# The last down product of a layer by token tiles, its weights split once, and half of its layer norm's moments on ScalarE

## The diff under test

The last chunk's eight weight slabs are loaded and split once, into eight places of their own (`last_w`) in memory that the MLP no longer uses, and serve both halves. The ring of four goes on to the next layer's first slabs (`place_free`).

Half 0 is computed as before. Half 1 runs tile by tile: for tile 4 both column halves with all four blocks f, then tile 5, and so on. VectorE takes the two sums of a tile (`sum_tile`) between passes of the first half's normalization. The passes are split into `center` and `spread_out`, which no longer stand in pairs.

The mean and the sum of squares of tiles 2 to 7 come from ScalarE (`moments`: a copy of the tile with the sum as accumulator, a one-column step for minus the mean, a square of the centred tile with the sum as accumulator). Tiles 0 and 1 keep the statistics on VectorE. Tile 7's moments in the first layer are placed in the second layer's program, behind the splitting of tiles 0 to 3.

The output is stored in two column halves, one by ScalarE, one by SP. At the layer boundary each of TensorE's first four transposes waits for its own bank's sum, no longer for four sums at once.

```diff
-    for _ in range(2):
-        for f in range(4):
-            for col in range(2):
-                yield "down", f, col
+    for f in range(4):
+        for col in range(2):
+            yield "down", f, col
...
 def last_place(n):
-    half, col, t = n // 8, n // 4 % 2, n % 4
-    return col, 4 * half + t, 4 * col + t
+    if n < 8:
+        col, t = divmod(n, 4)
+        return col, t, n
+    t, col = divmod(n - 8, 2)
+    return col, 4 + t, 4 * col + t
+
+def bank_summed(bank):
+    return SUMS * LAST + 8 + 2 * (bank % 4) + bank // 4 + 1
...
+        def place_free(engine, S, prev, n):
+            if n >= SLAB_LAST + 4:
+                engine.wait_ge(S["w_lo"], SLAB_LAST)
+            elif n >= SLAB_LAST:
+                engine.wait_ge(S["u_lo"], OPERANDS * LAST)
+            elif n >= RING:
+                done, value = RELEASE[n - RING]
+                engine.wait_ge(S[done], value)
+            elif prev:
+                done, value = RELEASE[SLAB_LAST + n - RING]
+                engine.wait_ge(prev[done], value)
...
+            if l == DEPTH - 1:
+                for t in range(TILES):
+                    sp.wait_ge(S["ln_done"], TILES + t + 1)
+                    sp.dma_start(out[0, P * t:P * t + P, W:2 * W], x[:, t, W:2 * W]).then_inc(stored, 16)
...
-                    if t == 0:
-                        pe.wait_ge(prev["d_sum"], SUMS * LAST + 12)
+            def sums_taken(n):
+                if l and n < 4:
+                    pe.wait_ge(prev["d_sum"], bank_summed(n))
...
+                pe.wait_ge(S["u_lo"], OPERANDS * LAST + 4)
+                for f in range(4):
+                    for col in range(2):
+                        pe.wait_ge(S["w_lo"], SLAB_LAST + 2 * f + col + 1)
+                        for b in range(4):
+                            if f == 0:
+                                pe.wait_ge(S["d_sum"], SUMS * (LAST - 1) + 4 * (6 if col == 0 else 5) + b + 1)
+                            last_product(0, b, col, f)
+                pe.wait_ge(S["u_lo"], OPERANDS * LAST + 8)
+                for b in range(4):
+                    for col in range(2):
+                        pe.wait_ge(S["d_sum"], SUMS * LAST + 4 * col + b + 1)
+                        for f in range(4):
+                            last_product(1, b, col, f)
...
+            def moments(l, S, t):
+                n, c = 6 * l + t - 2, slice(t - 2, t - 1)
+                act.wait_ge(S["d_sum"], SUMS * LAST + (4 + t + 1 if t < 4 else 8 + 2 * (t - 4) + 2))
+                if n:
+                    act.wait_ge(spread, n)
+                nc.scalar.activation(spare[:], x[:, t, :], ACT.Copy, accum_out=total[:, c]).then_inc(centered, 1)
+                act.wait_ge(centered, 2 * n + 1)
+                nc.scalar.activation(minus_mean[:, c], total[:, c], ACT.Copy, scale=-1.0 / D_MODEL).then_inc(centered, 1)
+                act.wait_ge(centered, 2 * n + 2)
+                nc.scalar.activation(spare[:], x[:, t, :], ACT.Square, bias=minus_mean[:, c],
+                                     accum_out=spread2[:, c]).then_inc(spread, 1)
...
                 split_hi(xhi, 0, range(8))
+                moments(l - 1, prev, TILES - 1)
                 for t in range(4, TILES):
...
-                if half == 0:
-                    weights_hi(range(SLAB_LAST, SLAB_LAST + 2))
-            weights_hi(range(SLAB_LAST + 2, N_SLABS))
+                weights_hi(range(SLAB_LAST + 4 * half, SLAB_LAST + 4 * half + 4))
+            for t in range(2, TILES - 1):
+                moments(l, S, t)
             if l == DEPTH - 1:
+                moments(l, S, TILES - 1)
                 for t in range(TILES):
                     act.wait_ge(S["ln_done"], TILES + t + 1)
-                    act.dma_start(out[0, P * t:P * t + P, :], x[:, t, :]).then_inc(stored, 16)
+                    act.dma_start(out[0, P * t:P * t + P, 0:W], x[:, t, 0:W]).then_inc(stored, 16)
...
+            def center(t):
+                if t >= 2:
+                    dve.wait_ge(spread, 6 * l + t - 1)
+                mean, op = (mv[:, t, 0:1], ALU.subtract) if t < 2 else (minus_mean[:, t - 2:t - 1], ALU.add)
+                ins = v_.scalar_tensor_tensor(out=x[:, t, :], in0=x[:, t, :], scalar=mean, in1=gain[:], op0=op, op1=ALU.mult)
...
+            center(0)
+            center(1)
+            center(2)
+            sum_tile(4)
+            center(3)
+            then(v_.tensor_scalar(ms[:, 2:4], spread2[:, 0:2], 1.0 / D_MODEL, LN_EPS, ALU.mult, ALU.add))
+            rsqrt(ms[:, 0:4], 4, rs1[:, 0:4], rs2[:, 0:4], rsi)
+            spread_out(0)
+            sum_tile(5)
+            spread_out(1)
+            spread_out(2)
+            sum_tile(6)
+            spread_out(3)
+            center(4)
+            center(5)
+            sum_tile(7)
 
             def finish():
-                dve.wait_ge(S["d_sum"], SUMS * LAST + 16)
+                center(6)
+                center(7)
+                then(v_.tensor_scalar(ms[:, 0:4], spread2[:, 2:6], 1.0 / D_MODEL, LN_EPS, ALU.mult, ALU.add))
+                rsqrt(ms[:, 0:4], 4, rs1[:, 0:4], rs2[:, 0:4], rsi)
                 for t in range(4, TILES):
-                    for col in range(2):
-                        statistics(t, col)
-                norm(4, 32)
+                    spread_out(t)
```

More of the change, by code:

```diff
@@ L152 @@
 SLAB_UP0 = SLABS.index(("up", 0, 0))
-SLAB_LAST = N_SLABS - 2 * KT
+SLAB_LAST = N_SLABS - KT
 def slab_up(c):
@@ L537, in build @@
         last_lo = tensor("last_lo", [P, 4, SEQ], F32R, R2)
+        last_w = [tensor(f"last_w{m}", [P, 2, W], F32R, (V0 if m < 4 else R2 + 48 * SEQ) + 8 * W * (m % 4)) for m in range(8)]
+        spare = tensor("spare", [P, D_MODEL], F32, R2 + 16 * SEQ)
         gain = tensor("gain", [P, D_MODEL], F32, R2 + 4 * TILES * N_ABC)
@@ L825, in gpsimd_layer @@
                     pool.wait_ge(w_loaded[slot], 16 * (turn_ + 1))
[L826 to L831, removed]
+                place_free(pool, S, l and prev, n)
                 if n in BY_SCALAR:
@@ L849, in tensor_layer, with turn_stream @@
             mm = nc.tensor.matmul
-            def turn_stream(cols, base, tiles=range(TILES), before=lambda t: None):
+            def turn_stream(cols, base, tiles=range(TILES), before=lambda t: None, bank_free=lambda n: None):
                 for t in tiles:
@@ new lines, in last_product @@
+            def last_product(half, b, col, f):
+                bank = 4 * col + b
+                tok = slice(W * half + P * b, W * half + P * b + P)
+                hi, lo = last_hi[half][:, f, P * b:P * b + P], last_lo[:, f, tok]
+                w_hi, w_lo = last_w[2 * f + col][:, 0], last_w[2 * f + col][:, 1]
+                mm(ps[:, bank, :], hi, w_hi, start=(f == 0), stop=False)
+                mm(ps[:, bank, :], hi, w_lo, start=False, stop=False)
+                last = mm(ps[:, bank, :], lo, w_hi, start=False, stop=(f == 3))
+                if f == 3:
+                    last.then_inc(S["d_ready"], 1)
@@ L1982, in add_common, with sum_last, sum_tile, spread_out @@
                 then_next_but_one(v_.tensor_tensor(xs, xs, common[:, t % 4], ALU.add))
[L1984 to L1993 removed]
+            def sum_last(n):
+                col, t, bank = last_place(n)
+                dve.wait_ge(S["d_ready"], SUMS * LAST + n + 1)
+                xs = x_at(t, col)
+                v_.tensor_tensor(xs, xs, ps[:, bank, :], ALU.add).then_inc(S["d_sum"], 1)
+            def sum_tile(t):
+                sum_last(8 + 2 * (t - 4))
+                sum_last(8 + 2 * (t - 4) + 1)
+            def center(t):
[3 more added lines that the diff above has]
+                ins = v_.scalar_tensor_tensor(out=x[:, t, :], in0=x[:, t, :], scalar=mean, in1=gain[:], op0=op, op1=ALU.mult)
+                steps[0] += 1
+                ins.then_inc(S["chain"], 1)
+            def spread_out(t):
+                xs = x[:, t, :]
+                v_.scalar_tensor_tensor(out=xs, in0=xs, scalar=rs1[:, t % 4:t % 4 + 1], in1=shift[:],
+                                        op0=ALU.mult, op1=ALU.add).then_inc(S["ln_done"], 1)
             for c in range(LAST):
```

93 lines of the change are left out of this document (35 added, 58 removed).

## The program it belongs to

```python
for l in range(DEPTH):                                   # DEPTH = 2
    proj = jnp.einsum('btd,dp->btp', x, w_in[l])         # P_IN = 2596 columns
    # ... four attention groups A, B, C, D on columns of proj ...
    mix = jnp.concatenate([o_a, o_b, o_c, o_d], axis=-1)
    x = layer_norm(DEEPNORM_ALPHA * x + jnp.einsum('btm,md->btd', mix, w_out[l]), ln_g[l, 0], ln_b[l, 0])
    hid = jnp.square(jax.nn.relu(jnp.einsum('btd,df->btf', x, w_up[l])))     # D_FF = 4096
    x = layer_norm(DEEPNORM_ALPHA * x + jnp.einsum('btf,fd->btd', hid, w_down[l]), ln_g[l, 1], ln_b[l, 1])
```

## The kernel as it stood

| | us |
|---|---|
| median of three runs | 2806.63 |
| profiled execution | 2810.08 |
| its span | 2808.3 |
| busy in the span: PE / DVE / ACT / POOL | 2697.7 / 1670.5 / 976.7 / 1283.9 |
| first layer's last products on TensorE | 1345.1 to 1390.0 |
| second projection of the second layer starts | 1427.03 |
| second layer's last products on TensorE | 2738.9 to 2783.7 |
| VectorE's last instruction ends | 2804.89 |

### Profiler output for the unedited kernel

The page is one execution under the profiler, slowest core; times in us unless marked ns, Lnnn a source line. Parts: engine busy times, 40 slices in busy tenths (PEclk is TensorE's granted clock), DMA queues, the critical chain, the costliest instruction groups (busy, mean ns, idle before and its releaser), DMA issues.

```text
span 2808.3 us, 36228 instructions
## 1 busy us (share of the span) xinstructions
PE 2697.7 (96%) x12768; PEld 2111.0 (75%) x12768; DVE 1670.5 (59%) x3364; ACT 976.7 (35%) x2011; POOL 1283.9 (46%) x1186
## 2 busy tenths in 40 slices
PE   8999999999999999999989999999999999999996
PEld 7788557668788888888777875676787888888885
DVE  3787776635644445544959867766364534345549
ACT  2466444442222212222225655443322222212231
POOL 5433700015665556665555345001156566556562
PEclk9999899999999999999999989999999999999998
DMA  5312334523310111110342132355323111111102
GB/s 153 86 48 56 70 80 90 130 106 94 117 45 20 60 61 61 57 44 27 96 135 55 46 80 47 76 109 117 113 90 106 57 32 32 60 60 60 57 19 101
DMA packets 98570, 207.41 MB, mean 74 GB/s; under 512 B 14138, under 2 KB 23290, under 8 KB 98106
## 3 DMA queue, kind: packets, MB, share of 16 engines
q1 hardware_dynamic: 88952, 177.68, 23.4%
q10 hardware_dynamic: 9440, 27.43, 2.7%
HBM read 142.24 MB, written 8.61 MB: 54 GB/s over the span
## 4 chain that ended last, share of the span: by engine, by line
PE 84%; DVE 10%; DMA 2%; issue 1%; SPq 1%; ACT 1%; ACTq 0%; POOL 0%; DVEq 0%
PE ps L1202 8%; PE ps L1203 8%; PE ps L1204 8%; PE ps L1089 8%; PE ps L1227 7%; PE ps L1226 7%; PE ps L1228 6%; PE ps L882 4%; PE ps L884 4%; PE ps L883 4%; PE ps L1137 2%; PE ps L1135 2%; PE ps L1136 2%; DVE x L1905 1%; PE ps L1031 1%
## 5 line engine op out<-in xcount | busy, mean ns | idle before, releaser
L838 POOL TENSOR_TENSOR wlo<-wraw,whi 128x512 fp32r<-128x512 f32 (+2 forms) x368 | 491.2, 1335 | 249.1 <-ACT whi L1287 227.2
L836 POOL CAST whi<-wraw 128x512 fp32r<-128x512 f32 (+2 forms) x272 | 184.0, 676 | 737.9 <-DMA wraw<-in_w_out 295.1
L1202 PE MATMUL ps<-xhi,whi 128*128 128x512 f32 x1024 | 406.7, 397 | 3.5 <-DVE xlo L1555 3.5
L1203 PE MATMUL ps<-xlo,whi 128*128 128x512 f32 x1024 | 406.6, 397 | 0.0
L1204 PE MATMUL ps<-xhi,wlo 128*128 128x512 f32 x1024 | 406.4, 397 | 0.0
L1976 DVE TENSOR_TENSOR common<-common,ps 128x512 f32<-128x512 f32 x104 | 69.6, 687 | 458.1 <-PE ps L1228 457.6
L1227 PE MATMUL ps<-wlo,op_hi 128*128 128x512 f32 x784 | 311.4, 397 | 0.0
L1226 PE MATMUL ps<-whi,op_hi 128*128 128x512 f32 x784 | 309.4, 395 | 0.0
L1228 PE MATMUL ps<-whi,op_lo 128*128 128x512 f32 x784 | 308.4, 393 | 0.0
L1423 ACT ACTIVATE probT<-ps 128x512 f32<-128x512 f32 (+2 forms) x456 | 204.8, 456 | 251.8 <-PE ps L1060 78.6
L838 POOL TENSOR_TENSOR wlo<-down_raw,whi 128x512 fp32r<-128x512 f32 x168 | 226.0, 1349 | 98.7 <-ACT whi L1287 92.0
(11 more groups left out here) (234 smaller groups left out, 5481.8 us busy)
## 6 DMA issues: line engine op xcount, KB each, us to landing
wraw<-in_w_up SPq DMA_DIRECT2D x144, 256.0 KB, 3.0
down_raw<-in_w_down SPq DMA_DIRECT2D x112, 256.0 KB, 3.6
wraw<-in_w_in SPq DMA_DIRECT2D x80, 256.0 KB, 2.7
slot<-q_part SPq DMA_DIRECT2D x72, 256.0 KB
slot<-k_part SPq DMA_DIRECT2D x72, 256.0 KB
wraw<-in_w_out SPq DMA_DIRECT2D x64, 256.0 KB, 2.8
wraw<-in_w_down SPq DMA_DIRECT2D x32, 256.0 KB, 2.6
slot<-q_part SPq DMA_DIRECT2D x48, 128.0 KB
```

Source lines behind the costliest of these rows:

```text
L838: nc.gpsimd.tensor_tensor(wlo[j][:, 0:w], loaded, whi[j][:, 0:w].bitcast(F32), ALU.subtract).then_inc(S["w_lo"], 1)
L1202: mm(ps[:, b, :], wh, xhi[:, k, tok], start=(k == 0), stop=False)
L1203: mm(ps[:, b, :], wh, xlo[:, k, tok], start=False, stop=False)
```

## Timing with the edit

Change in run time: -0.76%.

The changed kernel takes 2786.35 us (median of 4 runs, 2784.55 to 2790.88) beside 2806.99 for the kernel before on the same chip, a ratio of 0.9924 (95% interval 0.9911 to 0.9937). Two later sessions gave 0.9928 (0.9914 to 0.9941) and 0.9913 (0.9897 to 0.9929). The forecast was 2787.7, in a range of 2783 to 2796. The profiled execution took 2785.81 us, 24.3 less than that of before, and its chain has

The account below looks back on a forecast made before the run. TensorE carries 84% of the chain of waits, VectorE 10%, at layer boundary and end. Gains 10.7 + 8.2 = 18.9 us from the profiled 2810.1 give 2791.2; runs' median lies 3.5 lower: 2787.7, range 2783 to 2796.

Parts of the forecast that it names:

- (1): Half 1's sums, tile by tile between normalization passes: VectorE's list of work ends 0.7 us behind TensorE.
- (2): Moments on ScalarE: 2.8 us per tile, tiles 2 to 6 done before VectorE centers them, tile 7 without cover.
- (3): The kernel's end: last pass 8.9 us earlier, gain with stores 8.2 us, between bounds of 6.3 and 8.8.
- (4): Layer boundary: second normalization beside the first projection, second projection 9.5 to 11.8 us earlier, 10.7 taken.
- (5): Second loading and splitting of the last weights, said to have cost nothing; next layer's earlier splitting 0 to -0.3 us.
- (a): Rival: stores bound the end, the tail gives 6.3 us or less, time 2789.6 us and above; chance 10%.
- (b): Rival: ScalarE becomes the line, at 4.5 us per tile's moments the gain is 14.4 us, time 2792; chance 7%.
- (c): Rival: boundary gain lost, second projection waits for weights or saves; the tail alone would give 2798 us; chance 5%.
- (d): Rival: slower, moments delay saves and transposes' splitting; break-even at 5.9 us per moment, 2819 us at 7; chance 3%.

Follow-up runs that it names:

- experiment 4: The changed kernel with the moments of tiles 2 to 7 taken back to VectorE as statistics; 2802.65 us, ratio 0.9977 to the kernel before.
- experiment 12: The changed kernel with TensorE's layer-two waits filled by useless matmuls, tile 7's last-layer statistics on VectorE, stores from one queue; 2786.51 us, ratio 0.9918.
- experiment 11: The changed kernel with each tile's store as one of 512 KB from ScalarE's queue; 2786.47 us (one run).
- experiment 3: The changed kernel with six useless 128x512 subtractions on GpSimd in the last layer, from the end of the first pass on; 2791.51 us (one run).
- experiment 9: The changed kernel with twelve useless matmuls in TensorE's waits before the first two projections of layer two; 2785.91 us, ratio 0.9921.

## Afterwards

### Why the prediction was right, step by step

The boundary and the end, in us (second and fourth stretch), of one profile each, the change of three:

| kernel | boundary | end | sum |
|---|---|---|---|
| before | 81.94 | 51.79 | 133.7 |
| single splitting alone | 78.02 | 48.81 | 126.8 |
| and tile order, halved stores | 78.25 | 49.14 | 127.4 |
| and interleaving, statistics on VectorE | 80.49 | 49.22 | 129.7 |
| and moments on ScalarE (the change) | 71.68, 69.78, 69.76 | 42.93, 42.95, 42.94 | 114.6, 112.7, 112.7 |

(1) Sums beside TensorE: the list was right. Counted from the first sum, tiles 4 and 5 were summed at 11.3 and 17.2 us, forecast 11.6 and 17.8; VectorE ended 0.7 us behind TensorE, as said. But the list doesn't get shorter by its order, as experiment 4 shows: the gain that this step and step (2) share came with the moments, which the order gives time beside TensorE.

(2) Moments: 2.76 us for 2.8, for six of the eight tiles (more than the half that the title names). Tiles 2 to 6 were never waited for, tile 7 was, 1.53 us. The Trainium skill's rule ("ScalarE: Activation LUTs", Rules for kernel authors) would have tile 7's statistics on VectorE, 1.4 us earlier by the prediction's sum; experiment 12 did that, and the last pass came 0.7 earlier against the first sum (38.20 for 38.87): VectorE's work grew by 1.5 us, and the 2.2 us that it had waited went.

(3) The end: 8.9 us for 8.2, just above the upper bound of 8.8. The last pass came 9.5 us earlier against the first sum (48.38 to 38.87; the forecast had 8.9), and the store took 0.7 longer (4.06 for 3.4), the 0.7 that was allowed for it.

(4) The boundary: 10.3 us in the profile, inside 9.5 to 11.8, and 12.2, just above, where the clock held. Transposes to projection took 6.2, the second stage 6.3, at the short end of the 6.2 to 7.6 forecast. What was mis-sized is the first projection, 14.74 us for 12.8 in the first profile. That its two stretches gained 19.1 us, so near the forecast's 18.9, is partly luck: the clock took back 1.9.

(5) The weights: this step failed. "What they had cost is nothing, since the products ran without a gap" looked at TensorE alone. The second splitting stretched VectorE by 3.0 us in the end and 3.0 at the boundary, and the next layer's splitting by another 1.3 there; 3.9 of that reached the boundary's length. The row of 2.20 was read, but put down to the splitting for the next layer; it stands in the last layer, which has no next one, beside the second splitting of the last weights. The sum stayed right because the list of step (1) took every pass at 1.28 and every root chain at 2.4, so the gain of step (5) was counted under (3) and (4) with no cause named.

The forecast's 18.9 us stand against 21.0 by the two stretches where the first projection kept its clock (133.7 less 112.7), and 20.6, 20.1 and 24.9 by the medians of three sessions. Of the rivals, (a) fails by 4.06 us of store, (b) by 2.76 us per moment, (c) by the boundary; (d) is right as a mechanism, with its break-even at 5.3.

Left open: the first and third stretch. The third is 1325.2, 1326.3 and 1326.0 us in the changed kernel and 1329.5 before; but two variants that equal the changed kernel up to the end of it had 1328.1 (experiment 11) and 1330.2 (experiment 3), and experiment 9 had 1321.1. Its length goes with the granted clock: the traces record a clock of 0.50 for 41.0 us of it before, 30.7, 30.7 and 34.1 in the changed kernel, 34.1 in experiment 11, 37.5 in experiment 3 and 20.5 in experiment 9. Whether the change has a hand in that isn't settled. Nor was ScalarE's part tried without the interleaving, so what each of the two is worth without the other is known for the interleaving alone.

### What to carry to other kernels

Where an engine is busy from the first to the last instruction of a stretch, expect little of a new order alone (here none); count what leaves its list, and move that to an engine that is idle there. Before an operation is called free because the matmuls ran without a gap, look beside each unusually long row of the engine that ends last: what another engine did at that moment may be its cause. And break-even sums hold only as long as the work that follows stays hidden where it was.

### What the runs showed of the hardware

A GpSimd subtraction of 128x512 and a VectorE pass with both operands in SBUF stretch one another: the pass took up to 2.38 us instead of 1.28, six subtractions 11.47 instead of some 7.5, and even a VectorE step on 128x4 values 1.23 instead of 0.16. TensorE's granted clock fell to 0.50, the 1.2 GHz level, for some 3 us just after a projection began, behind 6 us of transposes and waiting, in one of three profiles of the changed kernel and not in the two others; the same 12.8 us of matmuls then took 14.7. The changed kernel's time goes with its mean granted clock: 2782.3 to 2783.0 us at 0.988 (three executions), 2786.9 and 2793.3 at 0.984 (two).
